# Context products of an expert's up matrix issued together with those of the previous expert's down matrix

### Which function is being tuned?

```python
def expert_choice_ffn(h, w_router, w_g, w_u, w_d):
    B, T, D = h.shape
    cap = EC_CAPACITY_FACTOR * T // N_EXPERTS
    aff = jax.nn.softmax(jnp.einsum('btd,de->bte', h.astype(jnp.float32),
                                    w_router.astype(jnp.float32)), axis=-1)
    top_w, top_idx = lax.top_k(jnp.swapaxes(aff, 1, 2), cap)
    bidx = jnp.arange(B)[:, None, None]
    xs = h[bidx, top_idx]
    hid = jax.nn.silu(jnp.einsum('becd,edf->becf', xs, w_g)) * jnp.einsum('becd,edf->becf', xs, w_u)
    ys = jnp.einsum('becf,efd->becd', hid, w_d) * top_w[..., None].astype(h.dtype)
    return jnp.zeros_like(h).at[bidx, top_idx].add(ys.astype(h.dtype))
```

### What does the change do?

The code of a context batch becomes a function, `context(kind, e, first)`. The gate and down batches stay behind the fourth slot of their matrix, and so does the up batch of expert 0. The up batches of experts 1 to 15 are issued right behind the down batch of the expert before, ahead of the four up slots; for each ring slot the tensor engine first waits for the load itself (`we_in`). The wait for the scaling of the context results ahead of an up batch goes. VectorE's `results(e)` waits also for the up batch of expert e+1 now. The early place of the last up batch (behind its second slot) goes as well.

```diff
+                def context(kind, e, first):
+
+                    ctx_out = {"g": PS[6][:, 0:GW], "u": PS[7][:, 0:GW], "d": PS[7][:, GW:2 * GW]}[kind]
+                    for c in range(4):
+                        if kind == "u" and e:
+                            pe.wait_ge(we_in[(first + c) % 8], 16 * ((first + c) // 8 + 1))
+                        for k in (2 * c, 2 * c + 1):
+                            lhs = (HC if kind == "d" else XCT[:, e % 2])[:, k % 2, 32 * c:32 * c + CAP_C]
+                            for j in range(4):
+                                ins = nc.tensor.matmul(ctx_out[32 * j:32 * j + CAP_C, :], lhs,
+                                                       WF[:, (first + c) % 8, k % 2, GW * j:GW * j + GW],
+                                                       start=(k == 0), stop=(k == KT - 1))
+                        ins.then_inc(ctx_used, 1)
+
                 def slot(q):
                     kind, e, kp = ORDER_W[q]
                     bank = {"g": 0, "u": 2, "d": 4}[kind]
-                    ctx_out = {"g": PS[6][:, 0:GW], "u": PS[7][:, 0:GW], "d": PS[7][:, GW:2 * GW]}[kind]
...
-                    ctx_at = 1 if (kind, e) == ("u", LAST) else 3
-                    if kp == ctx_at:
-                        if kind == "u" and e:
-                            pe.wait_ge(ys_made, 3 * e - 2)
-                        if ctx_at < 3:
-                            pe.wait_ge(h_made, q - kp + 4)
-                        for c in range(4):
-                            for k in (2 * c, 2 * c + 1):
-                                lhs = (HC if kind == "d" else XCT[:, e % 2])[:, k % 2, 32 * c:32 * c + CAP_C]
-                                for j in range(4):
-                                    ins = nc.tensor.matmul(ctx_out[32 * j:32 * j + CAP_C, :], lhs,
-                                                           WF[:, (q - kp + c) % 8, k % 2, GW * j:GW * j + GW],
-                                                           start=(k == 0), stop=(k == KT - 1))
-                            ins.then_inc(ctx_used, 1)
+                    if kp == 3 and (kind != "u" or e == 0):
+                        context(kind, e, q - 3)
+                    if kp == 3 and kind == "d" and e < LAST:
+                        context("u", e + 1, q + 1)
...
                 def results(e):
                     done(dve, "d", e)
+                    dve.wait_ge(ctx_used, at("u", e + 1, 3) + 1)
                     if e:
                         dve.wait_ge(y_out, 32 * e)
```

### Where does the old version spend its time?

The page is one execution under the profiler, slowest core; times in us unless marked ns, Lnnn a source line. Parts: engine busy times, 40 slices in busy tenths (PEclk is TensorE's granted clock), DMA queues, the critical chain, the costliest instruction groups (busy, mean ns, idle before and its releaser), DMA issues. The chain is left out here.

```text
span 2401.7 us, 45958 instructions
## 1 busy us (share of the span) xinstructions
PE 2290.4 (95%) x18032; PEld 2035.3 (85%) x18032; DVE 1413.2 (59%) x2762; ACT 1138.3 (47%) x1851; POOL 479.3 (20%) x600
## 2 busy tenths in 40 slices
PE   4999999999999999999999998949999999999996
PEld 3899999999999999999998997836777777777774
DVE  4563555645456363555642434487787787778766
ACT  5545445444454445445431203215665655666564
POOL 0111112102021111112110112422132223223212
PEclk8999999999999999999999999969999999999998
DMA  7012121120212112121257644345888888888877
GB/s 269 29 49 77 33 77 42 56 68 29 87 38 63 51 48 76 32 79 40 72 177 266 219 128 138 140 182 185 298 296 313 302 299 292 299 292 295 312 292 265
DMA packets 230651, 378.37 MB, mean 158 GB/s; under 512 B 12247, under 2 KB 162087, under 8 KB 230478
## 3 DMA queue, kind: packets, MB, share of 16 engines
q1 hardware_dynamic: 215668, 330.76, 38.5%
q0 software_dynamic: 14640, 44.97, 6.9%
q10 hardware_dynamic: 170, 0.05, 0.0%
HBM read 331.27 MB, written 44.60 MB: 157 GB/s over the span
## 5 line engine op out<-in xcount | busy, mean ns | idle before, releaser
L1032 PE MATMUL bank<-HT,W 128*128 128x384 f32 x5760 | 1049.7, 338 | 11.6 <-ACT HT L310 7.3
L1032 PEld LDWEIGHTS bank<-HT,W 128*128 128x128 f32 x5760 | 996.7, 188 | 15.6 <-issue 7.8
L2510 DVE TENSOR_TENSOR WL<-WF,WH 128x2048 fp32r<-128x2048 f32 x192 | 434.0, 2288 | 152.5 <-ACT WH L2411 152.3
L2411 ACT ACTIVATE WH<-WF 128x2048 fp32r<-128x2048 f32 x192 | 358.4, 1916 | 202.6 <-DMA WF<-in_w_e_down_dram 117.6
L2267 POOL DMA_INDIRECT x_d<-YS,IDX x15 | 86.3, 5753 | 504.2 <-DVE YS L2548 504.2
L2353 PE MATMUL bank<-WH,XH 128*128 128x512 f32 x512 | 167.9, 409 | 0.0
L2353 PE MATMUL bank<-WH,XL 128*128 128x512 f32 x512 | 160.0, 394 | 0.0
L802 PE MATMUL bank<-YO,W 128*128 128x384 f32 x864 | 157.8, 337 | 0.3 <-DVE YO L860 0.3
L802 PEld LDWEIGHTS bank<-YO,W 128*128 128x128 f32 x864 | 149.9, 188 | 2.9 <-DVE YO L860 0.6
L2359 PE MATMUL bank<-WL,XH 128*128 128x512 f32 x512 | 137.1, 390 | 0.0
L1611 POOL TENSOR_TENSOR KH<-X 128x256 f32<-128x256 f32 x32 | 26.5, 837 | 549.0 <-DVE X L1378 378.4
(11 more groups left out here) (306 smaller groups left out, 3425.8 us busy)
## 6 DMA issues: line engine op xcount, KB each, us to landing
WF<-in_w_e_gate_dram SPq DMA_DIRECT2D x64, 1024.0 KB, 8.1
WF<-in_w_e_up_dram SPq DMA_DIRECT2D x64, 1024.0 KB, 8.1
WF<-in_w_e_down_dram SPq DMA_DIRECT2D x64, 1024.0 KB, 9.5
W_FULL<-in_w_in_dram SPq DMA_DIRECT2D x80, 512.0 KB, 3.7
AM<-in_w_ada_dram SPq DMA_DIRECT2D x16, 1024.0 KB, 5.6
sg_d<-QR SPq DMA_DIRECT2D x48, 192.0 KB, 1.9
GL<-sg_d POOLq DMA_DIRECT2D x48, 192.0 KB, 3.7
AW<-in_w_ada_dram SPq DMA_DIRECT2D x4, 2048.0 KB, 17.0
```

The costliest lines, as they stand in the source:

```text
L1032: ins = nc.tensor.matmul(bank[:, 0:CH], W[:, slot, a, k, :], HT[:, b, k, at * CH:(at + 1) * CH], start=(i == 0 and k == 0), stop=(i == 2 a ...
L2411: nc.scalar.activation(WH[:, q % NR_], WF[:, q % 8], ACT.Copy).then_inc(h_made, 1)
L2510: nc.vector.tensor_tensor(WL[:, q % NR_], WF[:, q % 8], WH[:, q % NR_].bitcast(F32), ALU.subtract).then_inc(l_made, 1)
```

### How long did it take before?

| | |
|---|---|
| median time | 2403.28 us |
| profiled execution | 2403.38 us, span 2401.7 us |
| TensorE matmuls busy | 2290.4 us (95% of the span) |
| TensorE weight loads busy | 2035.3 us (85%) |
| VectorE busy | 1413.2 us (59%) |
| ScalarE busy | 1138.3 us (47%) |
| GpSimd busy | 479.3 us (20%) |
| DMA | 378.37 MB, mean 158 GB/s |

### Did it help?

About level: a run takes 0.31% less time than it did.

The kernel takes 2395.94 us after the change (median of 8 runs, 2393.34 to 2397.33) against 2403.54 us before (median of 8 runs, 2400.37 to 2404.83): a ratio of 0.9969, with a 95% interval of 0.9958 to 0.9980. That is 7.6 us less.

The account below looks back on a forecast made before the run. The prediction took TensorE time to bound the expert stage. Saved edges of 9.1 to 10.8 us, less 1 to 2 us at the end and about 1 us of waits, gave about 7.8 us: 2395.5 us, range 2390.5 to 2401.0.

Parts of the forecast that it names:

- saved edges: Expert stage, TensorE: each join removes one pair of batch edges without weight loads, 0.65 to 0.77 us; 14 give 9.1 to 10.8 us.
- a loss of 1 to 2 us at the end: Scatter-add path of expert 14: the step ahead about 2 us later, against perhaps 1 us from less overlap with weight loads.
- The up weights: Joined batch: up weights, needed 4 slots earlier, are loaded before the down batch begins at 1922.34 us; no stall.
- short waits on the hidden rows: TensorE's transposes in each expert: slack of 3.7 us shrinks to about nothing, up to 0.3 us per expert, about 1 us altogether.
- the strongest case for a slower kernel: Hidden rows late, VectorE 1 us behind in 15 experts: 15 us lost against 10 gained, about 2408 us; slower 0.08.

### Why the prediction had the time right and two of its steps wrong

The forecast was 2395.5 us, and 2395.94 us were measured. Two of its terms missed by some 5 us each, in opposite directions: 9.1 to 10.8 us of saved edges were 4.3 us, and a loss of 1 to 2 us at the end was a gain of 3.5 us. That the time came out so close is luck. (The terms as written add up to 6.1 to 8.8 us, whose middle is 7.5 us and not 7.8.)

**The main cause.** The gain of 7.6 us has two sources. Issuing the small context batch of an expert's up matrix directly behind that of the down matrix before it (a join) saves TensorE 0.3 us in each of 14 experts: an expert repeats every 46.33 us in place of 46.63, and a kernel with all batches joined but the last took 2399.38 us against 2403.03, 3.65 us less. The other source is the end of the expert stage. There the scatter-add of expert 14 is on the path that sets the end, and its instruction on GpSimd took 9.97 us before and 3.37 us after. With the last batch alone joined it took 3.36 us, the loads of the residual rows, which wait for the scatter, came 3.6 us earlier against the last weight loads, and the kernel took 2401.30 us, 1.7 us less (the interval of this time alone reaches to no change). In the profiled executions the kernel after is 0.5 us ahead where the expert stage begins, 4.3 us more by 14 joins and 3.5 us more by the scatter; 1.9 us are given back behind that, which leaves 6.4 us. The 3.65 and 1.7 us are 5.4 of the 7.6 us; the other 2.2 us lie within the intervals of the runs, and no run accounts for them.

**The saved edge was said to be 0.65 to 0.77 us per expert: it was 0.32 us, less than half.** The step that failed is the price of the second half of a joined batch. I took the 3.15 us that its weight loads span, and counted 0.35 us ahead and 0.42 us behind as all that an edge costs. What was measured: appended to another batch, the second half moves the next slot by 3.45 us, not 3.15, and its removal from the old place frees 3.77 us. The difference is 0.32 us. The likely reason is that stretches without a weight load are not idle time of TensorE: the matmuls of a batch start together with its first load and last 3.65 us in the profile's rows, whose ends are modelled, against 3.15 us of loads. No run tests this reason. The four waits for the loads inside the joined batch are not the reason: with one wait in their place the joined batch took the same 7.03 us and the kernel 2395.44 us.

**The end was said to lose 1 to 2 us: it gained 3.5 us up to the residual loads.** It was right that the scaling step would come later, by 2.21 us against the last weight loads. The step that failed is that the long scatter was put down to those loads, with perhaps 1 us to be had. It is held by VectorE. In the kernel before, VectorE runs without a pause, and the scatter, started 0.37 us into a train of four subtractions, ends 1.45 us behind the last of them. With a pause of 0.23 us behind the first subtraction, nothing joined, and the scatter's start where it was, it ended 1.44 us behind the first, took 3.36 us, and the kernel took 2401.67 us against 2404.27. The joined batch also makes VectorE pause, by accident and at another place: it waits 2.13 us for the batch ahead of the scaling step, and then runs the four subtractions without a pause. With nothing joined and a wait of 1.59 us put there, the scatter took 3.37 us too. In both the scatter also starts later against the weight loads, and no run separates the one from the other there.

The Trainium skill has a rule that bears on this, in "SBUF — State Buffer", section "SBUF: two separate sides": GpSimd and VectorE contend for one pair of ports, which whoever starts first holds for its whole instruction. It counts among the holders a VectorE operation with two inputs in SBUF, against a GpSimd operation that reads SBUF. The traces agree in that VectorE's subtractions have two such inputs and that each of the 15 scatters, before and after, ends 1.44 to 1.49 us behind the end of one. They differ in how long GpSimd is held: each scatter starts inside the first subtraction, and a hold of one instruction would let it through behind that, but in the kernel before it was held over two of them in 13 experts and over four in expert 14. The same page, in "A bandwidth-pool intuition that's wrong (but worth ruling out)", gives some 115 ns behind VectorE's end for a blocked transfer of its own measurement; here the scatter's instruction, with its own work in it, ends 1.44 us behind. That it is these ports that hold it is not shown by any run here.

**The up weights were said to be there in time: right.** They were issued at 1906.66 us, and the second half of the joined batch began at 1923.47 us without idle time.

**About 1 us was set aside for short waits on the hidden rows: the change added none.** VectorE's last multiplication ended at 1898.56 us and TensorE's transposes began at 1898.66 us, directly behind the loads ahead of them (1897.76 us and 0.87 us of them). Only in the last expert does TensorE wait for the hidden rows, 2.1 us, as before the change. The slack was used up but for 0.1 us, so the strongest case for a slower kernel was close but did not come.

**Not forecast: 1.9 us were given back behind the residual loads.** From their issue to the end of the span took 37.4 us before and 39.3 us after. In the other five profiled kernels it took 37.9 to 39.0 us, so part of that belongs to the single execution. What it hangs on was not tried.

### What carries over to other kernels?

Price a batch of small tiled matmuls by how far it moves the next instruction, from a fixed load ahead to a fixed load behind, not by the span of its weight loads: here 3.45 us against 3.15. Where an indirect transfer issued from GpSimd is on the path to the end, look at what VectorE does while it runs. If the instruction ends a fixed time behind one of VectorE's operations, a short pause in VectorE's train may shorten the path: here one of 0.23 us gave 2.6 us of kernel time, where the 14 joins gave 3.65.

### What did the runs show that I had not expected?

Two wait instructions, put in at different places of VectorE's program, each shortened the kernel: by 1.9 us (2401.17 against 2403.03) and by 2.6 us (2401.67 against 2404.27). The interval of the first reaches to no change, that of the second does not. The scatter's instruction takes one of a few lengths. It took 3.36 to 3.41 us when it was let through behind the first of VectorE's subtractions, 5.61 us in the steady state before, and 9.97 us behind four; the differences are 2.20 us and 3 times 2.2 us, the pace of those subtractions.

The kernel before holds the same comparison within itself. Its timeline at the scatters of the first two experts:

```profile
1695.96 4.61 DVE L2510 TENSOR_TENSOR WL<-WF,WH 128x2048 fp32r<-128x2048 f32 x2
1696.33 3.40 POOL L2267 DMA_INDIRECT x_d<-YS,IDX  x1 [34.81 <-DVE YS L2548]
...
1742.64 4.49 DVE L2510 TENSOR_TENSOR WL<-WF,WH 128x2048 fp32r<-128x2048 f32 x2
1743.01 5.61 POOL L2267 DMA_INDIRECT x_d<-YS,IDX  x1 [35.36 <-DVE YS L2548]
```

At the first, the two subtractions take 4.61 us in place of 4.49: the second starts 0.12 us later, and the scatter is through behind the first. At the second, and at the 12 that follow, there is no such delay, and it is through behind the second subtraction. What comes next there, two operations of line 2516 from 1747.04 us, reads one input from a bank and does not hold it. Only expert 14 has four subtractions in a row.

It stays open why a pause ahead of the scaling step goes with a short scatter. With all batches joined the four subtractions run without a pause, in 8.89 us as before, and the scatter starts 0.36 us into the first, where it started 0.37 us before. Yet it is let through behind the first. Something ahead of the train seems to matter, what VectorE did or when the scatter comes against the weight loads, and no run here shows which.
